# A SwiGLU block's down-projection by seven block products instead of eight, in a phase of its own after the gate/up products, on one Trainium2 core

## The chip, the cores and the metric

One core of one Trainium2 chip runs the program. The time is device time in microseconds (us) of one execution. The kernel before was timed three times. A trace of one more execution of it shows what each engine did: PE (TensorE matmuls) with its weight loads PEld, DVE (VectorE), ACT (ScalarE), POOL (GpSimd), and SP, whose queue issues the transfers to and from HBM here.

## What is computed

One layer of an encoder trunk on 2048 + 256 = 2304 tokens of width 1024. Only its last part, the SwiGLU block, is touched:

```python
h = x + mixed @ w_out
gu = rms_norm(h, norm2) @ w_gate_up          # 1024 -> 2 * 2816
gate, up = jnp.split(gu, 2, axis=-1)
return h + (jax.nn.silu(gate) * up) @ w_down  # 2816 -> 1024
```

## The kernel before

All of the block is in `swiglu` (L2520). Every fp32 product is made of three passes with operands split into a high and a low part (`triple`, L83: high by high, high by low, low by high), so each 128-row piece of a product is three matmuls. A high part is a cast on ACT, a low part is a subtraction on DVE.

The 2304 tokens are taken in NG = 3 groups of 768. For each group the 2816 hidden channels are taken in NC = 11 pairs of 128, so there are NQ = 33 rounds; round q belongs to group g = q // 11 and is round c = q % 11 of it. A round has two **gate/up runs**, `run(2q)` for the gate and `run(2q + 1)` for the up half. A run is the product (256 channels by 1024) times (1024 by 768 tokens), made with Strassen's scheme in Winograd's form: both sides are cut into 2 x 2 blocks, and seven block products (STEPS) take the place of eight. A step is 4 x 3 = 12 matmuls of 384 columns, a run is 84.

- The weights' four raw blocks (A11, A12, S3, A22) are fetched by SP (`bring_w`), each as soon as the matching step of the run two runs earlier has freed its place. POOL makes the four sums (`sums(s)`), ACT casts them in two parts (`weight_high`), DVE makes the low parts (`weight_low(s, 0)` and `(s, 1)`). There is one set of these tiles for the gate and one for the up half.
- During a run ACT copies the first product out of PSUM (`copy_first`) and DVE combines the seven products (`second`, `third`, four `corner`s). The four banks are used again within the run: step 5 of steps 0 to 6 may start only when DVE has made U2 in `second(s)`, step 6 only after corner C11.
- After the gate run ACT applies silu (`bend`); after each corner of the up run POOL multiplies (`temper`, four of 128x384).
- In rounds 2 to 7 of groups 0 and 1, sums of the next group's tokens are made as well, in **pieces**, two in a round through one buffer: SP fetches four tiles (`bring_piece`), POOL does four small operations (`sum_piece`), SP stores them (`store_piece`). Each fetch waits for the landing of the previous store.
- The **lowering** of a round, `lower(q)`, is the plain product of its 256 x 768 activations with 256 rows of w_down: 12 outputs of 128x512, each 2 x 3 matmuls of 512 columns, 72 in all. PE does it one round late, between the two runs of the next round. DVE adds each output into `h`, kept in SBUF (`add`, L3033).

So PE's order is run(2q), lower(q-1), run(2q+1). Each engine's queue is one list written out by hand, and each engine works through its own in order; the waits are on semaphores.

## Time and profile before

| | |
|---|---|
| median of 3 executions | 2821.93 us (2817.18 to 2825.1) |
| the profiled execution | 2825.88 us; its span 2824.1 us |
| mean granted clock of PE over the span | 0.988 |
| PE busy | 2729.8 us (97%) |
| DVE, ACT, POOL busy | 1897.3, 1227.0, 1028.6 us |
| the SwiGLU block | about 1282 us to 2824 us of the span |

A matmul's busy time overlaps that of the next one, since they are pipelined; what a matmul costs is the distance between the starts of two. An instruction's idle time and its releaser say what it waited for.

### The profile page before, as it was taken

The page shows a single profiled execution, that of the slowest core. Times are in us where ns is not written, and L with a number is a line of the kernel's source. Part 1 is how long each engine was busy: PE and PEld are TensorE (multiplying, and loading weights), DVE is VectorE, ACT ScalarE, POOL GpSimd, SP SyncE. Part 2 cuts the span into 40 slices and gives each one's busy share as a digit, 9 for nine tenths or more (in the row PEclk, how much of TensorE's full clock was granted, in tenths as well). Part 3 has the DMA queues.
Part 4 walks back from the last instruction along what each step waited for, and adds up shares of the span by engine and source line. Part 5 has one row for each costly group of instructions (what it writes and reads, how often), then busy time and mean ns, then how long its engine had stood idle before and what let it go on. Part 6 is the DMA issues. An engine that isn't in the chain of part 4 may idle for free.

```text
span 2824.1 us, 38126 instructions
## 1 busy us (share of the span) xinstructions
PE 2729.8 (97%) x14180; PEld 2472.8 (88%) x14180; DVE 1897.3 (67%) x2611; ACT 1227.0 (43%) x1937; POOL 1028.6 (36%) x887
## 2 busy tenths in 40 slices
PE   6989999999998999999999999999999999999999
PEld 5878889888887888878999999899999989999998
DVE  6765676778567787767666666766666676566665
ACT  5564654444547787864232323332222333232321
POOL 1123121233212454465353534344544434343422
PEclk8999999999999999999999999999999999999999
DMA  6476997876897454444223221723332262222221
GB/s 217 140 253 199 295 251 242 281 216 181 228 255 200 118 140 125 135 153 154 86 86 94 86 86 57 246 64 94 87 97 90 72 211 91 68 72 64 71 69 67
DMA packets 388480, 405.30 MB, mean 144 GB/s; under 512 B 46270, under 2 KB 323390, under 8 KB 388007
## 3 DMA queue, kind: packets, MB, share of 16 engines
q1 hardware_dynamic: 358728, 322.50, 38.8%
q0 software_dynamic: 29568, 80.36, 8.8%
q8 instruction: 114, 1.87, 0.3%
q14 instruction: 70, 0.57, 0.1%
HBM read 292.14 MB, written 110.64 MB: 143 GB/s over the span
## 4 chain that ended last, share of the span: by engine, by line
PE 87%; DVE 5%; DMA 4%; ACT 2%; issue 2%; POOL 0%; SPq 0%; DVEq 0%; POOLq 0%; ACTq 0%
PE ff_banks L85 11%; PE ff_banks L87 11%; PE ff_banks L86 11%; PE ff_down L85 7%; PE ff_down L86 7%; PE ff_down L87 7%; PE pr_acc L85 4%; PE pr_acc L86 4%; PE pr_acc L87 4%; PE pr_gen L85 3%; PE pr_gen L87 3%; PE pr_gen L86 2%; PE am_mix L85 2%; PE am_mix L87 2%; PE am_mix L86 2%
## 5 line engine op out<-in xcount | busy, mean ns | idle before, releaser
L2788 POOL TENSOR_TENSOR ff_alo_raw<-ff_alo_raw,ff_silu 128x384 f32<-128x384 f32 x132 | 196.7, 1490 | 695.3 <-DVE ff_alo_raw L3011 621.7
L3033 DVE TENSOR_TENSOR ff_h<-ff_h,ff_down 128x512 f32<-128x512 f32 x396 | 264.0, 683 | 157.3 <-PE ff_down L87 154.6
L85 PE MATMUL pr_acc<-pr_xhi,pr_whi 128*128 128x386 f32 (+1 forms) x864 | 306.9, 355 | 15.2 <-DVE pr_xlo L1465 15.2
L85 PE MATMUL ff_banks<-ff_xhi,ff_ghi 128*128 128x384 f32 x924 | 313.4, 339 | 6.3 <-DVE ff_glo L3021 3.8
L85 PE MATMUL ff_down<-ff_dhi,ff_ahi 128*128 128x512 f32 x792 | 313.0, 395 | 3.5 <-issue 3.5
L86 PE MATMUL ff_down<-ff_dlo,ff_ahi 128*128 128x512 f32 x792 | 313.0, 395 | 0.0
L87 PE MATMUL ff_down<-ff_dhi,ff_alo 128*128 128x512 f32 x792 | 312.7, 395 | 0.0
L87 PE MATMUL ff_banks<-ff_xhi,ff_glo 128*128 128x384 f32 x924 | 312.0, 338 | 0.0
L86 PE MATMUL ff_banks<-ff_xlo,ff_uhi 128*128 128x384 f32 x924 | 311.1, 337 | 0.0
L85 PE MATMUL ff_banks<-ff_xhi,ff_uhi 128*128 128x384 f32 x924 | 310.7, 336 | 0.0
L86 PE MATMUL ff_banks<-ff_xlo,ff_ghi 128*128 128x384 f32 x924 | 310.7, 336 | 0.0
L87 PE MATMUL ff_banks<-ff_xhi,ff_ulo 128*128 128x384 f32 x924 | 310.1, 336 | 0.0
L86 PE MATMUL pr_acc<-pr_xlo,pr_whi 128*128 128x386 f32 (+1 forms) x864 | 297.5, 344 | 0.0
L87 PE MATMUL pr_acc<-pr_xhi,pr_wlo 128*128 128x386 f32 (+1 forms) x864 | 296.0, 343 | 0.0
L2885 ACT CAST ff_ahi<-ff_alo_raw 128x384 fp32r<-128x384 f32 x132 | 67.8, 514 | 396.4 <-POOL ff_alo_raw L2788 396.2
L85 PEld LDWEIGHTS pr_acc<-pr_xhi,pr_whi 128*128 128x128 f32 x864 | 166.6, 193 | 27.2 <-DVE pr_xlo L1465 17.9
L85 PEld LDWEIGHTS ff_down<-ff_dhi,ff_ahi 128*128 128x128 f32 x792 | 148.5, 187 | 39.3 <-issue 4.4
L85 PEld LDWEIGHTS ff_banks<-ff_xhi,ff_ghi 128*128 128x128 f32 x924 | 173.8, 188 | 8.0 <-DVE ff_glo L3021 4.8
L87 PEld LDWEIGHTS ff_down<-ff_dhi,ff_alo 128*128 128x128 f32 x792 | 148.4, 187 | 36.3
L86 PEld LDWEIGHTS ff_down<-ff_dlo,ff_ahi 128*128 128x128 f32 x792 | 148.5, 188 | 34.7
L85 PEld LDWEIGHTS ff_banks<-ff_xhi,ff_uhi 128*128 128x128 f32 x924 | 173.4, 188 | 2.2 <-DVE ff_ulo L3021 0.8
L86 PEld LDWEIGHTS ff_banks<-ff_xlo,ff_uhi 128*128 128x128 f32 x924 | 173.4, 188 | 1.4
(305 smaller groups left out, 6500.1 us busy)
## 6 DMA issues: line engine op xcount, KB each, us to landing
ff_glo_raw<-w_gate_up SPq DMA_DIRECT2D x132, 256.0 KB, 3.0
ff_ulo_raw<-w_gate_up SPq DMA_DIRECT2D x132, 256.0 KB
ff_dlo_raw<-w_down SPq DMA_DIRECT2D x66, 512.0 KB, 4.4
pr_raw<-w_in SPq DMA_DIRECT2D x108, 256.0 KB, 6.1
f_dram<-fi_out POOLq DMA_DIRECT2D x32, 512.0 KB, 3.9
fs_a<-f_dram SPq DMA_DIRECT2D x32, 512.0 KB, 8.4
pr_xs<-x SPq DMA_DIRECT2D x18, 512.0 KB, 6.3
xkeep_dram<-pr_xs SPq DMA_DIRECT2D x18, 512.0 KB, 4.8
```

The lines of the kernel that those rows point to most:

```text
L85: pe.matmul(out, still[0], moving[0], start=start, stop=False)
L86: pe.matmul(out, still[0], moving[1], start=False, stop=False)
L87: return pe.matmul(out, still[1], moving[0], start=False, stop=stop)
L2788: pool.tensor_tensor(block(prod, c), block(prod, c), silu[c][:], ALU.mult).then_inc(tempered, 1)
L2885: act.copy(block(ahi, c), block(prod, c)).then_inc(a_high, 1)
L3033: dve.tensor_tensor(h[j][:, o], h[j][:, o], down(v), ALU.add).then_inc(added, 1)
```

## The change

Only `swiglu` and two scratch tensors in HBM change. The hidden activations are no longer lowered round by round. A group now has two phases.

**Phase one** is the 22 gate/up runs, back to back. PSUM is now eight banks of one tensor, and even and odd runs use different halves. When a round's four activation blocks are made (in `acts[q % 2]`), DVE makes four sums of them (`act_sums`, 128x384 each) and SP stores the seven blocks to HBM (`store_act`, 1.38 MB). In group 0, rounds 2 to 7, w_down is made ready too, once for all groups: SP fetches a pair of its row tiles (`bring_pair`, 1 MB), DVE makes four sums of 128x512 (`down_sums(q, 0)` and `(q, 1)`), SP stores them (`store_pair`, 1 MB). Eleven pairs are spread over these six rounds.

**Phase two** lowers the whole group: `lower(g)` runs seven block products (P1, P2, P6, P5, P7, P3, P4), each over all 11 rounds' channels, that is NI = 77 steps. A step is 3 x 3 = 9 matmuls of 512 columns. Its operands come from HBM through a ring of five slots: 256 KB of w_down or its sums and 192 KB of activations, cast on ACT (`ring_high`), subtracted on DVE (`ring_low`). A slot is refilled when PE has fed on it five steps earlier. The tokens of the next group (seven tiles of 768 KB) are fetched during phase two, between steps 11 and 29. POOL adds products into tiles of h, DVE finishes them (`finish`) and SP stores half rows of y.

```diff
+        def act_sums(q):
+            held = acts[q % 2]
+            dve.wait_ge(tempered, 4 * q + 4)
+            dve.tensor_tensor(held[:, S1], held[:, S3], held[:, A22], ALU.add).then_inc(a_summed, 1)
+            dve.wait_ge(a_summed, 4 * q + 1)
...
+        def down_sums(q, odd):
...
+            dve.wait_ge(draw_in, 16 * (n + 1))
...
+            dve.tensor_tensor(t1, b12, b11, ALU.subtract).then_inc(d_summed, 1)
...
+        def bring_ring(g, i):
...
+            if i >= RING:
+                sp.wait_ge(fed, step_of(g, i - RING) + 1)
...
+            sp.dma_start(din[slot][:], src).then_inc(ring_in[slot], 16)
...
+            sp.dma_start(ain[slot][:], act_dram[g, STILL[p], k]).then_inc(ring_in[slot], 16)
...
+        def lower(g):
+            for i in range(NI):
+                p, k, slot = i // NC, i % NC, i % RING
+                if k == 0:
+                    bank_free(g, p)
+                pe.wait_ge(part_low, 2 * step_of(g, i) + 2)
+                for j in range(NT):
+                    tok = slice(j * P, (j + 1) * P)
+                    last = triple(pe, lowered_in(p, j), (ahi[slot][:, tok], alo[slot][:, tok]), (dhi[slot][:], dlo[slot][:]), k == 0, k == NC - 1)
+                last.then_inc(fed, 1)
...
+        def ring_high(g, i):
+            slot = i % RING
+            act.wait_ge(ring_in[slot], ring_value(g, i))
+            act.copy(dhi[slot][:], din[slot][:]).then_inc(part_high, 1)
+            act.copy(ahi[slot][:], ain[slot][:]).then_inc(part_high, 1)
...
 (vector, main)
+                if c:
+                    act_sums(q - 1)
+                down_sums(q, 0)
+                if q:
                     weight_low(2 * q + 1, 0)
+                second(2 * q)
...
+                down_sums(q, 1)
                 s = 2 * q + 1
+                if q + 1 < NQ:
                     weight_low(s + 1, 0)
+                second(s)
...
                 if c == NC - 1:
+                    act_sums(q)
+                    lower(g)
```

The order of the instructions moves at three places that matter below.

**DVE, start of an even round-half.** Before, in group 0 around round 2: the additions into h with the low parts of the weights (L3021) between them, then `second` of the up run (ff_u from ff_r and the banks).

```order
L3021 TENSOR_TENSOR ff_ulo<-ff_ulo_raw,ff_uhi 128x1536
L3033 TENSOR_TENSOR ff_h_187<-ff_h_187,ff_down 128x512
L3033 TENSOR_TENSOR ff_h_188<-ff_h_188,ff_down 128x512 x2
L3021 TENSOR_TENSOR ff_ulo<-ff_ulo_raw,ff_uhi 128x2048
L3033 TENSOR_TENSOR ff_h_189<-ff_h_189,ff_down 128x512 x2
L3033 TENSOR_TENSOR ff_h_190<-ff_h_190,ff_down 128x512 x2
L2990 TENSOR_TENSOR ff_u_202<-ff_r_201,ff_banks 128x384
```

Now, in round 3 of group 0: the four activation sums of the round before (L3122 to L3127), the four sums of a w_down pair (L3138 to L3143), the first low part of the up half's weights (L3149), and only then `second(2q)` (L3088, L3090).

```order
L3122 TENSOR_TENSOR ff_act_185<-ff_act_185 128x384
L3124 TENSOR_TENSOR ff_act_185<-ff_act_185 128x384
L3125 TENSOR_TENSOR ff_act_185<-ff_act_185 128x384
L3127 TENSOR_TENSOR ff_act_185<-ff_act_185 128x384
L3138 TENSOR_TENSOR ff_dsum<-ff_draw 128x512
L3139 TENSOR_TENSOR ff_dsum<-ff_draw 128x512
L3141 TENSOR_TENSOR ff_dsum<-ff_draw,ff_dsum 128x512
L3143 TENSOR_TENSOR ff_dsum<-ff_dsum,ff_draw 128x512
L3149 TENSOR_TENSOR ff_ulo<-ff_ulo_raw,ff_uhi 128x1536
L3088 TENSOR_TENSOR ff_u_192<-ff_r_191,ff_banks 128x384
L3090 TENSOR_TENSOR ff_v_193<-ff_u_192,ff_banks 128x384
```

The low part of the up half's weights has moved from behind `second(2q)` to before it, and eight new operations stand ahead of both.

**SP, the same place.** Before: store of a piece, fetch of the next, the gate half's weights.

```order
L2659 DMA xsum_dram<-ff_piece 128x4x128
L2651 DMA ff_piece<-xt_dram 128x128 x4
L2620 DMA ff_glo_raw<-w_gate_up 128x4x128 x4
L2659 DMA xsum_dram<-ff_piece 128x4x128
L2666 DMA ff_dlo_raw<-w_down 128x1024 x2
```

Now, from the late piece's store of one round to the second pair of the next:

```order
L2710 DMA xsum_dram<-ff_piece 128x4x128
L2702 DMA ff_piece<-xt_dram 128x128 x4
L2723 DMA ff_draw<-w_down 128x2x1024
L2669 DMA ff_glo_raw<-w_gate_up 128x4x128
L2734 DMA act_dram<-ff_act_186 128x7x384
L2669 DMA ff_glo_raw<-w_gate_up 128x4x128
L2730 DMA dsum_dram<-ff_dsum 128x4x512
L2669 DMA ff_glo_raw<-w_gate_up 128x4x128 x2
L2710 DMA xsum_dram<-ff_piece 128x4x128
L2723 DMA ff_draw<-w_down 128x2x1024
```

The fetch of a w_down pair stands behind a piece's store and the four fetches of the next piece.

**DVE, the turn from phase one to phase two** (there is no such place before). Behind the last corners of round 10 stand its activation sums, and then the ring's first step:

```order
L3109 TENSOR_TENSOR ff_act_185<-ff_v_193,ff_banks 128x384
L3122 TENSOR_TENSOR ff_act_185<-ff_act_185 128x384
L3124 TENSOR_TENSOR ff_act_185<-ff_act_185 128x384
L3125 TENSOR_TENSOR ff_act_185<-ff_act_185 128x384
L3127 TENSOR_TENSOR ff_act_185<-ff_act_185 128x384
L3178 TENSOR_TENSOR ff_dlo_202<-ff_dlo_raw,ff_dhi_197 128x512
L3180 TENSOR_TENSOR ff_alo_217<-ff_alo_raw,ff_ahi_212 128x384
```

The low parts that PE's first lowering step needs come behind the sums, which wait for POOL's last multiplication. POOL's own order is as before: four multiplications of the round, the late piece, four sums for the up half's weights, the early piece, four sums for the gate half's.

## Rows read from the trace of the kernel before

**Rows 1.** The page: busy times, and two lines of the 40 slices.
```profile
PE 2729.8 (97%) x14180; PEld 2472.8 (88%) x14180; DVE 1897.3 (67%) x2611; ACT 1227.0 (43%) x1937; POOL 1028.6 (36%) x887
...
PEclk8999999999999999999999999999999999999999
...
GB/s 217 140 253 199 295 251 242 281 216 181 228 255 200 118 140 125 135 153 154 86 86 94 86 86 57 246 64 94 87 97 90 72 211 91 68 72 64 71 69 67
```

**Rows 2.** Groups of instructions: line, engine, tiles, count; busy us, mean ns; idle before.
```profile
L85 PE MATMUL ff_banks<-ff_xhi,ff_ghi 128*128 128x384 f32 x924 | 313.4, 339 | 6.3 <-DVE ff_glo L3021 3.8 <-ACT ff_r L2875 2.1 <-DVE ff_xlo L3057 0.4
L85 PE MATMUL ff_down<-ff_dhi,ff_ahi 128*128 128x512 f32 x792 | 313.0, 395 | 3.5 <-issue 3.5
...
L3033 DVE TENSOR_TENSOR ff_h<-ff_h,ff_down 128x512 f32<-128x512 f32 x396 | 264.0, 683 | 157.3 <-PE ff_down L87 154.6
...
L2906 ACT CAST ff_dhi<-ff_dlo_raw 128x1024 fp32r<-128x1024 f32 x66 | 68.9, 1048 | 31.6 <-DMA ff_dlo_raw<-w_down 31.6
L2885 ACT CAST ff_ahi<-ff_alo_raw 128x384 fp32r<-128x384 f32 x132 | 67.8, 514 | 396.4 <-POOL ff_alo_raw L2788 396.2
```

**Rows 3.** PE's timeline: start, us; twelve matmuls apart in a run, twelve in the lowering.
```profile
1554.79 0.34 PE L87 MATMUL ff_banks<-ff_xhi,ff_glo 128*128 128x384 f32 x1
...
1556.87 0.33 PE L87 MATMUL ff_banks<-ff_xhi,ff_glo 128*128 128x384 f32 x1
...
1565.58 0.39 PE L87 MATMUL ff_down<-ff_dhi,ff_alo 128*128 128x512 f32 x1
...
1568.38 0.39 PE L87 MATMUL ff_down<-ff_dhi,ff_alo 128*128 128x512 f32 x1
```

**Rows 4.** DVE's timeline: corner and low parts, the last one beside POOL's sums.
```profile
1593.22 0.55 DVE L3011 TENSOR_TENSOR ff_alo_raw<-ff_u,ff_banks 128x384 f32<-128x384 f32 x1
1593.68 2.29 DVE L3021 TENSOR_TENSOR ff_glo<-ff_glo_raw,ff_ghi 128x2048 fp32r<-128x2048 f32 x1
...
1598.29 1.21 DVE L3025 TENSOR_TENSOR ff_dlo<-ff_dlo_raw,ff_dhi 128x1024 fp32r<-128x1024 f32 x1
...
1599.88 0.54 DVE L3015 TENSOR_TENSOR ff_alo<-ff_alo_raw,ff_ahi 128x384 fp32r<-128x384 f32 x1
...
1618.33 2.76 DVE L3021 TENSOR_TENSOR ff_ulo<-ff_ulo_raw,ff_uhi 128x1536 fp32r<-128x1536 f32 x1
```

**Rows 5.** POOL's timeline: multiplication, first and last of four sums, piece, contended sum.
```profile
1591.15 1.01 POOL L2788 TENSOR_TENSOR ff_alo_raw<-ff_alo_raw,ff_silu 128x384 f32<-128x384 f32 x1 [15.41 <-DVE ff_alo_raw L3011]
...
1604.62 1.30 POOL L2759 TENSOR_TENSOR ff_ulo_raw<-ff_ulo_raw 128x512 f32<-128x512 f32 x1
...
1608.73 1.29 POOL L2765 TENSOR_TENSOR ff_ulo_raw<-ff_ulo_raw 128x512 f32<-128x512 f32 x1
1610.70 0.46 POOL L2776 TENSOR_TENSOR ff_piece<-ff_piece 128x128 f32<-128x128 f32 x1 [0.68 <-POOL ff_ulo_raw L2765]
...
1619.56 2.69 POOL L2765 TENSOR_TENSOR ff_glo_raw<-ff_glo_raw 128x512 f32<-128x512 f32 x1
```

**Rows 6.** SP's timeline: a piece's store, and the fetch that waits for it.
```profile
1604.57 0.37 SPq L2659 DMA_DIRECT2D xsum_dram<-ff_piece  x1
1606.86 1.76 SPq L2651 DMA_DIRECT2D ff_piece<-xt_dram  x4
```

**Rows 7.** Transfers of the SwiGLU block: count, KB each, median us from issue to landing.
```profile
ff_dlo_raw<-w_down SPq DMA_DIRECT2D x64, 512.0 KB, 4.4
ff_glo_raw<-w_gate_up SPq DMA_DIRECT2D x127, 256.0 KB, 3.0
...
y<-ff_h SPq DMA_DIRECT2D x18, 512.0 KB, 2.7
...
ff_xlo_raw<-xsum_dram SPq DMA_DIRECT2D x8, 768.0 KB, 7.3
```

**Rows 8.** PE's timeline around a gap at the block's start.
```profile
1291.37 0.34 PE L87 MATMUL ff_banks<-ff_xhi,ff_glo 128*128 128x384 f32 x1
1293.77 0.53 PE L85 MATMUL ff_banks<-ff_xhi,ff_ghi 128*128 128x384 f32 x1 [2.07 <-ACT ff_r L2875]
...
1297.30 0.36 PE L87 MATMUL ff_banks<-ff_xhi,ff_glo 128*128 128x384 f32 x1
```

More of the change, by code:

```diff
@@ new lines, in swiglu, with same_banks, bank, before_on @@
+    first = [at(f"first{j}", [P, 512], 45184 + 2048 * j) for j in range(NT)]
+    second_sum = [at(f"second{j}", [P, 512], 51328 + 2048 * j) for j in range(NT)]
+    out = [at(f"out{i}", [P, 512], 57472 + 2048 * i) for i in range(YRING)]
+    banks = r.ps("banks", [P, 8, 512])
+    def same_banks(s):
+        return s % 2 == 0 or s == 1
+    def bank(s, b):
+        return banks[:, (4 if same_banks(s) else 0) + b, 0:HT]
+    def before_on(s):
+        return None if s in (0, 3) else s - 1 if s in (1, 2) else s - 2
@@ new lines, in bring_h @@
+        def bring_h(g, p):
+            half, n = FINISH_AT[p]
+            for j in range(NT):
+                f = finish_number(g, p, j)
+                t, slot = GT * g + NT * half + j, f % YRING
+                if p == FINISH[0] and j == 0:
+                    for s in range(2):
+                        q = NC * (g + 1) - 1 - s
+                        sp.wait_ge(act_out[q % 2], 16 * (q // 2 + 1))
+                if f >= YRING:
+                    sp.wait_ge(stored[slot], 16 * (f // YRING))
+                sp.wait_ge(h_out[t % 2], 16 * (t // 2 + 1))
+                sp.dma_start(out[slot][:], h_dram[t, :, 512 * n:512 * n + 512]).then_inc(h_in[slot], 16)
@@ L2686, in ahead_weights, with store @@
+        def store(g, p):
+            half, n = FINISH_AT[p]
+            for j in range(NT):
+                f = finish_number(g, p, j)
+                sp.wait_ge(finished, f + 1)
+                sp.dma_start(y[GT * g + NT * half + j, :, 512 * n:512 * n + 512], out[f % YRING][:]).then_inc(stored[f % YRING], 16)
         def ahead_weights():
@@ L2696, in ahead_rows @@
                 bring_x(0, x)
+        def lower(g):
+            for i in range(RING - 1, NI):
+                p, k = i // NC, i % NC
+                bring_ring(g, i)
+                if g < NG - 1 and i >= NC and i % 3 == 0 and (i - NC) // 3 < 7:
+                    bring_x(g + 1, ORDER[(i - NC) // 3])
+                if k == 0 and p in FINISH:
+                    bring_h(g, p)
+                if k == 9 and p - 1 in FINISH:
+                    store(g, p - 1)
+            store(g, P4)
         def main(close):
@@ L2787, in temper, with raise_out @@
             pool.wait_ge(bent, 4 * q + 1 + TURN[c])
-            pool.tensor_tensor(block(prod, c), block(prod, c), silu[c][:], ALU.mult).then_inc(tempered, 1)
+            block = acts[q % 2][:, HELD[c]]
+            pool.tensor_tensor(block, block, silu[c][:], ALU.mult).then_inc(tempered, 1)
             pool.wait_ge(tempered, 4 * q + n + 1)
+        def raise_out(g, p):
+            for j in range(NT):
+                f = finish_number(g, p, j)
+                pool.wait_ge(h_in[f % YRING], 16 * (f // YRING + 1))
+                if p == P2:
+                    pool.wait_ge(kept, NT * g + j + 1)
+                else:
+                    pool.wait_ge(summed, sum_number(g, P7 if p == P4 else P5, j))
+                held = (second_sum if p in (P7, P3) else first)[j]
+                pool.tensor_tensor(out[f % YRING][:], out[f % YRING][:], held[:], ALU.add).then_inc(raised, 1)
+                pool.wait_ge(raised, f + 1)
         def ahead_weights():
@@ L2797, in main @@
             for q in range(NQ):
+                g, c = q // NC, q % NC
                 if q:
@@ L3162, in main @@
-            for v in range(NV):
-                add(NQ - 1, v)
+                third(s)
+                for b in (C22, C21, C12):
+                    corner(s, b)
+                if q == 0:
+                    keep_row(1)
+                if c == NC - 1:
+                    act_sums(q)
+                    lower(g)
         return ahead, main
```

499 lines of the change are left out of this document (247 added, 252 removed).

## The prediction, made before the changed kernel ran

> **What bounds the kernel now.** I read the page first. PE is busy 97% of the span at nearly full clock, the next engine, DVE, 67% [rows 1]. So time can only be won by giving PE less to do, and a wait that PE doesn't have today is paid in full. The grouped rows tell how little PE waits in the block: 6.3 us in all before the 924 first matmuls of the gate runs' triples, 3.5 us before the 792 of the lowering [rows 2]. Then the timeline, for what a matmul costs. In a run, twelve matmuls take 1556.87 - 1554.79 = 2.08 us, in the lowering 1568.38 - 1565.58 = 2.80 us, or 0.233 us each [rows 3]. A step of a run is thus 2.08 us, a run (84) 14.6 us, a lowering (72) 16.8 us, a round 46.0 us. The important thing is not in these rows but in their order: today a lowering stands between any two runs of a kind, so from the end of run s to the start of run s + 2 there are 14.6 + 16.8 = 31.4 us, in which POOL, ACT and DVE make run s + 2's weights ready in the one set of tiles that run s has just freed.
>
> **What the change takes away.** Per group 7 x 11 x 9 = 693 matmuls of 512 columns for 11 x 72 = 792: 297 fewer over three groups, at 0.233 us: **-69.3 us**. Casts and low parts for the ring cost ACT and DVE more work in phase two, but there is room (below).
>
> **What it adds to a round.** The 31.4 us shrink to the one run of 14.6 us. I go through a round by the clock, with t = 0 at the start of run(2q). Durations: corner 0.55, DVE on two SBUF operands 0.54 (384 columns), 1.21 (1024), 2.29 (2048), so by interpolation 0.67 (512) and 1.75 (1536) [rows 4]; POOL's multiplication 1.01, its four weight sums 1608.73 + 1.29 - 1604.62 = 5.4, a piece operation 0.46 (four with gaps 2.2) [rows 5]. One more thing is seen there: while POOL's sum at 1619.56 took 2.69 us instead of 1.3, DVE's low part of 1536 columns beside it took 2.76 instead of 1.75 [rows 4, 5]. The two engines' operations on SBUF pairs exclude each other, so where they meet their times add.
>
> *A plain round.* Last corner of the run before at 0.65, POOL's last multiplication until 1.75. Now POOL's sums for the up half (5.4) and DVE's four activation sums (4 x 0.54 = 2.2) meet: both done at 1.85 + 7.6 = 9.45. DVE's first low part of the up weights needs those sums and now stands ahead of `second`: until 11.25. U2 at 11.85. PE wants it for step 5, at 5 x 2.08 = 10.4. Stall **1.4 us**. Everything else is in time: the gate half's sums start at the end of run(2q), its low part is done some 7.3 us into run(2q + 1), 3 us before that run's step 5. There are 17 plain rounds with a round before them in their group (3 in group 0, 4 in group 1, 10 in group 2): **+24 us**. From both sides: nothing, if POOL's and DVE's meeting costs only half and a multiplication is a little early; 3 each, if it meets more.
>
> *A round after a late piece* (rounds 3 to 8 of group 1, round 8 of group 0: 7). POOL's sums start 2.2 later, behind the piece. Stall 1.4 + 2.2 = 3.6: **+25 us**; bounds 2 and 5.5 each.
>
> *A round with w_down pairs* (rounds 3 to 7 of group 0). Here SP's queue decides. The late piece is summed beside the activation sums, done at about 5.6. Its store is then issued, the next piece's fetches follow 1606.86 - 1604.57 = 2.3 later (they wait for the landing) and take 1.76 to issue [rows 6]: 9.7. Only then is the pair's fetch issued. The trace has no 1 MB fetch; two of 512 KB issued together land 4.4 us after issue [rows 7], so with the second issue some 4.8, and behind the pieces' traffic I take 5.0: 14.7. Four sums of 128x512 (4 x 0.67): 17.4. Low part: 19.2. U2: 19.8. Stall 9.4, and 0.8 more in the next rounds, since the up run's last corner is then late too. In the second half, run(2q)'s step 5 ends at about 22, only then is A22 of the gate weights refetched (3.0 us [rows 7]), POOL's sums meet the second pair's sums, and U2 of run(2q + 1) comes at 35.7 against 34.4 wanted: 1.3. Last, PE's clock: after a gap of 2.4 us eleven matmuls took 3.53 us instead of 1.93, the lower of the two levels, 1.2 GHz: 1.6 us more [rows 8]. A gap of 9 us should cost at least that. Per round 9.4 + 0.8 + 1.3 + 1.6 = 13.1, four times; round 7, with one pair, 11.8; round 2, whose first pair is fetched early but whose sums stand in the same line (12.15 + 1.75 + 0.55 = 14.5 against 10.4, and 1.3 later), 5.4. Sum **+69 us**; bounds 35 (a stall of 6 each and no clock) and 90.
>
> By the Trainium skill (DMA: Bandwidth & Descriptors, Anatomy of one DMA) a transfer takes 2.0 us plus its bytes at 436 GB/s, so that 1 MB would take an estimated 4.4 us. By that the pair lands 0.6 us earlier, the sum is 3 us lower. The page gives it for the other kind of queue, and no row here has such a fetch alone, so I keep 5.0.
>
> **The turn into phase two.** PE's first lowering step needs the low parts of ring step 0, which stand on DVE behind round 10's activation sums, which wait for POOL's last multiplication: 1.85 + 2.2 + 0.67 + 0.54 and semaphores = 5.4 us after the end of the run. PE has nothing else queued. With the clock's 1.6: 7.0, three times: **+21 us**; bounds 13 and 26. The turn back costs nothing: weights and rows of the next group are ready while PE lowers.
>
> **Phase two itself.** A step is 9 x 0.233 = 2.10 us and moves 448 KB: 218 GB/s, below the 295 that a fortieth of the span reached [rows 1]. The ring gives a slot 4 x 2.10 = 8.4 us from being freed to being wanted. It needs: two issues (0.8), landing of the second (3.0 [rows 7] to 3.5), two casts on ACT (384 columns 0.51, 1024 1.05, so 512 0.62 [rows 2]: 1.15), the last low part 0.54, semaphores 0.2: 5.7 to 6.2. Slack 2.2 us. DVE works 1.21 of 2.10, ACT 1.15. So mostly no wait. What eats the slack: 768 KB of next tokens every third step in groups 0 and 1, seven times (7.3 us to landing alone [rows 7]; with the ring 343 GB/s), their low parts of 1.75 on DVE, the finishing additions (3 x 0.68 [rows 2]). I take 5 to 6 us for each of the first two groups, 4 for the last: **+15 us**; bounds 4 and 60, where the upper one is 15% over 231 steps less what overlaps.
>
> Here the Trainium skill (DMA: Bandwidth & Descriptors, Specifications) has about 358 GB/s as HBM's limit for one core. By that 343 would just pass and the loads of tokens would cost nothing; by the profile's 295 they'd want 16% more time over some 19 steps, 6 us a group. No row decides it.
>
> **The end.** After PE's last matmul DVE has three additions, not one (0.69 each), before the last store (2.7 us [rows 7], as now): **+1.4 us**.
>
> **Sum.** -69.3 + 24 + 25 + 69 + 21 + 15 + 1.4 = +86. The profiled execution took 2825.9 us, 4 above the median of the three; against the median the forecast is 2821.9 + 86 = **2908 us**.
>
> **Rivals.**
> - *A, the forecast*, chance 0.55, its own range 2865 to 2950: the added operations stand in the way in phase one, most in group 0.
> - *B, the other side*, 0.09: the preparation hides. Place: U2 of the even runs. It decides if DVE has U2 by 10.4 us also in the pair rounds, that is, if the pair's fetch were issued some 9 us earlier than by SP's list. Then only the turns remain: -69.3 + 21 + 1.4 = -47, 2775 us. For it speaks DVE's load of 67% [rows 1]; against it the order of the queues.
> - *C*, 0.16: the pair chain and the turns are as computed, but the 24 plain and piece rounds are in time and the lowering nearly (5): -69.3 + 69 + 21 + 5 + 1.4 = +27, 2849 us. It takes only 1.4 to 3.6 us of earliness in POOL.
> - *D*, 0.14: the ring can't keep pace. It decides from a cycle of 10.5 us (five steps) on. At 12.5 us a step takes 2.5: 231 x 0.4 = 92 in place of 15, 2985 us. For it: landings of 7.3 us in this very block [rows 7]. Against: those are 768 KB in bunches.
> - *E*, 0.06: as C, but the pairs cost 40: -2, about 2820 us, no change to be seen.
>
> Within 0.3% (8 us) is about what a measurement can tell here from no change. B and some of E are faster: 0.11; same: 0.05; slower 0.84. The range from 2835 to 2995 leaves out B, E and the far ends of A and D.
>
> **What would show it.** In the changed kernel: starts of matmuls 0.233 us apart in phase two, and phase two about 162 to 170 us a group; PE idle before the even runs' step 5, about 1.4 us in group 2, 3.6 in group 1's rounds 3 to 8, 9 in group 0's rounds 3 to 7, with a group 0 phase one longer than group 2's by some 70 us; the granted clock low after these; a gap of 5.4 us ahead of each lowering. I am wrong if PE waits before other steps (weights late at step 0 or 1, say), if the ring's low parts release PE again and again in phase two, or if the even runs flow through.

## The result, and the profile after

The changed kernel takes **2919.2 us** (median of four, 2912.6 to 2924.4) against 2823.5 us for the kernel before (median of four), timed beside it: a ratio of **1.034, 95% interval 1.0325 to 1.0356**. It is slower, by 95.7 us. The page of its profiled execution (span 2922.6 us), to lay beside [rows 1]:

```profile
PE 2709.2 (93%) x13883; PEld 2441.6 (84%) x13883; DVE 1926.4 (66%) x2718; ACT 1338.4 (46%) x2210; POOL 1073.0 (37%) x923
...
PEclk8999999999999999999888999999999999999999
...
GB/s 210 144 265 195 304 248 227 281 202 189 248 244 141 134 148 118 141 130 178 211 188 174 131 249 264 183 118 130 151 119 200 285 228 108 113 110 128 155 240 226
```

PE has 297 matmuls less, as wanted, but its busy time fell only 20.6 us and its share from 97% to 93%. Besides the first, three fortieths have a lower clock: they hold group 0's rounds 3 to 7. The grouped rows (L3088 is `second`, L3180 the ring's last low part) show where PE waits; [rows 2] had 6.3 and 3.5 us in the first two places:

```profile
L85 PE MATMUL ff_banks<-ff_xhi,ff_ghi 128*128 128x384 f32 x924 | 325.7, 352 | 87.6 <-DVE ff_u L3088 84.3
...
L85 PE MATMUL ff_banks<-ff_dhi,ff_ahi 128*128 128x512 f32 x693 | 280.9, 405 | 41.1 <-DVE ff_alo L3180 40.7
...
L85 PE MATMUL ff_banks<-ff_xhi,ff_uhi 128*128 128x384 f32 x924 | 311.3, 337 | 5.5 <-DVE ff_u L3088 4.3
```

Nearly all of it is in the places that the prediction names: U2 of the even runs, and the ring's low parts. Of the 41.1 us in front of the lowerings' matmuls 16.7 are the three turns, and 24.4 come up inside the lowerings, in 36 stalls. Round 4 of group 0 shows how U2 comes late. Its even run starts at 1428.11. SP's timeline, then DVE's with the four activation sums done at 1434.2, then PE's:

```profile
1434.57 0.37 SPq L2710 DMA_DIRECT2D xsum_dram<-ff_piece  x1
1436.87 1.77 SPq L2702 DMA_DIRECT2D ff_piece<-xt_dram  x4
1438.67 0.43 SPq L2723 DMA_DIRECT2D ff_draw<-w_down  x1
...
1433.52 0.70 DVE L3127 TENSOR_TENSOR ff_act<-ff_act 128x384 f32<-128x384 f32 x1
1444.70 0.69 DVE L3138 TENSOR_TENSOR ff_dsum<-ff_draw 128x512 f32<-128x512 f32 x1 [10.48 <-DMA ff_draw<-w_down]
...
1447.24 1.75 DVE L3149 TENSOR_TENSOR ff_ulo<-ff_ulo_raw,ff_uhi 128x1536 fp32r<-128x1536 f32 x1
1448.91 0.55 DVE L3088 TENSOR_TENSOR ff_u<-ff_r,ff_banks 128x384 f32<-128x384 f32 x1
...
1449.51 0.69 PE L85 MATMUL ff_banks<-ff_xhi,ff_ghi 128*128 128x384 f32 x1 [10.75 <-DVE ff_u L3088]
```

Read it backwards: PE waits 10.75 us for U2, U2 stands behind the low part, the low part behind the pair's sums, and DVE did nothing for 10.48 us ahead of those, since the pair was fetched only after the piece. Behind this wait PE's matmuls start 0.32 us apart and no longer 0.17, at a granted clock of 0.50 of 2.4 GHz: the lower level, for twelve matmuls here.

The stretches of PE's phases, each with PE's busy time and its granted clock (rounds 3 to 7 of group 0; rounds 3 to 8 of group 1; group 2's runs; then the three lowerings, and last the 46 us of the first in which the next group's tokens are fetched):

```profile
core 0: us, PE busy (x) PEld busy (x) DVE busy (x) ACT busy (x) POOL busy (x), PEclk, DMA share, GB/s
...
1384.00:1600.00 216.00, 158.38 (x838) 155.54 (x837) 111.82 (x147) 47.58 (x50) 105.09 (x101) 0.87 0.59 192
1968.00:2170.00 202.00, 184.58 (x1010) 182.37 (x1009) 106.08 (x132) 57.23 (x60) 138.85 (x117) 0.96 0.43 131
2413.00:2750.00 337.00, 326.24 (x1851) 322.44 (x1851) 217.76 (x247) 103.14 (x115) 176.84 (x124) 1.00 0.38 113
1700.00:1879.00 179.00, 168.32 (x695) 131.25 (x696) 117.39 (x179) 87.29 (x157) 23.92 (x16) 0.98 0.79 257
2235.00:2413.00 178.00, 166.92 (x692) 129.88 (x693) 117.21 (x177) 87.12 (x157) 23.55 (x16) 0.99 0.79 258
2749.00:2918.00 169.00, 165.44 (x693) 130.96 (x693) 104.67 (x171) 76.80 (x149) 17.98 (x12) 0.98 0.76 240
...
1720.00:1766.00 46.00, 42.73 (x181) 33.12 (x179) 25.54 (x40) 21.89 (x40) 4.59 (x3) 1.00 0.93 316
```

The lowering's matmuls want 693 x 0.2333 = 161.7 us. From their first matmul on they take 178, 178 and 168. PE's stalls there are short, and the rows show two kinds. The stall at 1732.39 has no part of POOL's in it: ACT's cast came late, at 1730.53, since the activations asked for at 1722.56, behind a fetch of tokens, took 7.9 us to land (3.9 at the median). The stall at 1735.86 is behind POOL's three additions into h, beside which DVE's low parts take 1.63 and 1.78 us for 0.55 and 0.69. PE's timeline, ACT's, DVE's, POOL's:

```profile
1732.39 0.50 PE L85 MATMUL ff_banks<-ff_dhi,ff_ahi 128*128 128x512 f32 x1 [0.86 <-DVE ff_alo L3180]
1735.86 0.50 PE L85 MATMUL ff_banks<-ff_dhi,ff_ahi 128*128 128x512 f32 x1 [1.11 <-DVE ff_alo L3180]
...
1730.53 0.62 ACT L3030 CAST ff_dhi<-ff_dlo_raw 128x512 fp32r<-128x512 f32 x1 [2.19 <-DMA ff_alo_raw<-act_dram]
...
1731.18 0.69 DVE L3178 TENSOR_TENSOR ff_dlo<-ff_dlo_raw,ff_dhi 128x512 fp32r<-128x512 f32 x1 [2.06 <-ACT ff_dhi L3030]
1731.79 0.55 DVE L3180 TENSOR_TENSOR ff_alo<-ff_alo_raw,ff_ahi 128x384 fp32r<-128x384 f32 x1
...
1734.17 1.63 DVE L3180 TENSOR_TENSOR ff_alo<-ff_alo_raw,ff_ahi 128x384 fp32r<-128x384 f32 x1
1735.73 1.78 DVE L3178 TENSOR_TENSOR ff_dlo<-ff_dlo_raw,ff_dhi 128x512 fp32r<-128x512 f32 x1
...
1732.21 4.75 POOL L2898 TENSOR_TENSOR ff_out<-ff_out,ff_first 128x512 f32<-128x512 f32 x3 [35.38 <-ACT ff_first L3040]
```

And the landings that answer to [rows 7]:

```profile
act_dram<-ff_act SPq DMA_DIRECT2D x33, 1344.0 KB, 6.1
ff_alo_raw<-act_dram SPq DMA_DIRECT2D x231, 192.0 KB, 3.9
...
ff_draw<-w_down SPq DMA_DIRECT2D x11, 1024.0 KB, 6.4
...
ff_xlo_raw<-xsum_dram SPq DMA_DIRECT2D x8, 768.0 KB, 6.6
```

For sums by phase I take, here and below, each run's and each lowering's length from its first matmul's start to the next one's, less 14.61 or 161.7 us. "Block" is the span's end less the start of the block's first matmul (1282.48 before, 1281.45 after). "Pair" is rounds 2 to 7 of group 0, "piece" the seven rounds after a late piece, "plain" the other rounds from 1 on, "turns" the gaps ahead of the lowerings. In y2, y4, y5 and y6 the pairs lie in other rounds, but the columns count the same ones.

| kernel | median us | ratio (95%) | block | pair | piece | plain | turns | lowerings |
|---|---|---|---|---|---|---|---|---|
| before | 2823.5 | 1 | 1541.6 | | | | | |
| changed | 2919.2 | 1.034 (1.0325-1.0356) | 1641.2 | 76.9 | 31.2 | 13.7 | 17.2 | 16.7, 16.5, 6.6 |
| x1_pair_early | 2889.7 | 1.024 (1.0227-1.0257) | 1610.6 | 49.6 | 28.7 | 14.0 | 17.4 | 16.0, 16.4, 7.5 |
| x2_u2_first | 2892.2 | 1.025 (1.0233-1.0267) | 1610.0 | 65.1 | 20.6 | 8.4 | 19.0 | 15.1, 14.1, 6.8 |
| x3_no_pairs | 2862.5 | 1.015 (1.0133-1.0167) | 1578.9 | 20.0 | 29.6 | 14.3 | 17.4 | 14.7, 15.1, 6.9 |
| x4_turn | 2908.1 | 1.031 (1.0291-1.0322) | 1629.7 | 78.2 | 27.3 | 14.0 | 0.2 | 20.0, 19.5, 9.5 |
| x5_no_tokens | 2906.1 | 1.029 (1.0275-1.0309) | 1621.1 | 77.6 | 29.0 | 12.1 | 17.1 | 9.1, 8.7, 6.5 |
| x6_ring4 | 2967.5 | 1.051 (1.0493-1.0523) | 1683.8 | 77.2 | 27.4 | 14.0 | 17.4 | 31.7, 36.3, 19.1 |
| y1_both_first | 2880.2 | 1.020 (1.0182-1.0213) | 1599.6 | 67.9 | 13.8 | 1.6 | 17.1 | 15.2, 15.3, 8.0 |
| y2_candidate | 2850.6 | 1.010 (1.0082-1.0115) | 1571.3 | 26.2 | 19.4 | 13.8 | 0 | 19.8, 22.0, 8.4 |
| y3_tokens8 | 2925.6 | 1.037 (1.0351-1.0382) | 1646.1 | 75.3 | 30.4 | 14.0 | 17.9 | 19.4, 21.3, 7.1 |
| y4_all | 2836.6 | 1.005 (1.0036-1.0067) | 1557.1 | 24.2 | 4.7 | 9.7 | 0 | 23.5, 24.6, 9.7 |
| y5_smooth | 2815.7 | 0.998 (0.9966-0.9991) | 1538.1 | 23.0 | 5.2 | 9.7 | 0 | 17.7, 16.9, 4.8 |
| y6_last | 2797.6 | 0.992 (0.9903-0.9928) | 1518.6 | 22.3 | 2.3 | 10.6 | 0 | 7.2, 14.6, 0.9 |

The medians are of four executions or more, the last six columns are of one execution, the profiled one. The two don't always agree: against the changed kernel x5's block is 20.1 us shorter and its median 13.1, x3's 62.3 and 56.8, x6's 42.6 longer and its median 48.2, x2's 31.2 shorter and its median 27.0. For the others the difference is under 3 us.

### The profile page after: what moved, and what is told of

Same layout as the page of the kernel before. It is cut to its first block and busy times, and to the rows that moved or that the text cites. A ratio compares the mean times of both kernels' runs of the same rounds, so it can differ in the third digit from the quotient of the medians.

```text
span 2922.6 us, 38287 instructions
## 1 busy us (share of the span) xinstructions
PE 2709.2 (93%) x13883; PEld 2441.6 (84%) x13883; DVE 1926.4 (66%) x2718; ACT 1338.4 (46%) x2210; POOL 1073.0 (37%) x923
## 5 line engine op out<-in xcount | busy, mean ns | idle before, releaser
L85 PE MATMUL pr_acc<-pr_xhi,pr_whi 128*128 128x386 f32 (+1 forms) x864 | 306.3, 354 | 13.9 <-DVE pr_xlo L1465 13.9
L85 PE MATMUL ff_banks<-ff_dhi,ff_ahi 128*128 128x512 f32 x693 | 280.9, 405 | 41.1 <-DVE ff_alo L3180 40.7
L3178 DVE TENSOR_TENSOR ff_dlo<-ff_dlo_raw,ff_dhi 128x512 fp32r<-128x512 f32 x231 | 170.4, 738 | 177.3 <-ACT ff_dhi L3030 176.7
L3030 ACT CAST ff_dhi<-ff_dlo_raw 128x512 fp32r<-128x512 f32 x231 | 143.4, 621 | 293.6 <-DMA ff_alo_raw<-act_dram 290.1
L87 PE MATMUL ff_banks<-ff_dhi,ff_alo 128*128 128x512 f32 x693 | 275.9, 398 | 0.0
L86 PE MATMUL ff_banks<-ff_dlo,ff_ahi 128*128 128x512 f32 x693 | 275.9, 398 | 0.0
L2885 POOL TENSOR_TENSOR ff_act<-ff_act,ff_silu 128x384 f32<-128x384 f32 x132 | 195.6, 1482 | 158.8 <-DVE ff_act L3109 151.4
L3149 DVE TENSOR_TENSOR ff_glo<-ff_glo_raw,ff_ghi 128x1536 fp32r<-128x1536 f32 x66 | 134.5, 2038 | 162.0 <-POOL ff_glo_raw L2861 162.0
L85 PEld LDWEIGHTS ff_banks<-ff_dhi,ff_ahi 128*128 128x128 f32 x693 | 131.8, 190 | 89.6 <-DVE ff_alo L3180 40.5
L86 PEld LDWEIGHTS ff_banks<-ff_xlo,ff_ghi 128*128 128x128 f32 x924 | 180.9, 196 | 0.1
L87 PEld LDWEIGHTS ff_banks<-ff_xhi,ff_glo 128*128 128x128 f32 x924 | 180.5, 195 | 0.0
```

The costliest lines, as they stand in the source:

```text
L85: pe.matmul(out, still[0], moving[0], start=start, stop=False)
L86: pe.matmul(out, still[0], moving[1], start=False, stop=False)
L87: return pe.matmul(out, still[1], moving[0], start=False, stop=stop)
L2885: pool.tensor_tensor(block, block, silu[c][:], ALU.mult).then_inc(tempered, 1)
L3030: act.copy(dhi[slot][:], din[slot][:]).then_inc(part_high, 1)
L3149: dve.tensor_tensor(wlo[p][:, o], wraw[p][:, o], whi[p][:, o].bitcast(F32), ALU.subtract).then_inc(w_low, 1)
```

## The experiments

**The pair earlier.** All edits of the x runs are to the changed kernel, one thing each. First, the fetch that U2 hangs on, at the end of the round before:

```diff
-                bring_pair(q, 0)
...
+                if q >= FIRST_PAIR:
+                    bring_pair(q + 1, 0)
                 store_piece(q, 1)
```

> Edit: on SP the fetch of the next w_down pair stands ahead of the late piece's store instead of behind the next piece's fetches; DVE's order is untouched. Theory 1 (the queues' order sets the waits): the pair has landed before DVE asks for it, so U2 in rounds 3 to 7 of group 0 comes at about 17 us of the round in place of 21.4 (POOL's sums and DVE's eight operations still exclude each other), each of these stalls falls from about 11 to 6.5 us: 22 us faster than the changed kernel, about 2897 us. Theory 2 (traffic: 8.7 MB a round in group 0 make the landings long, whatever the order): 0 to 5 us faster. Theory 3 (POOL and DVE are simply full in these rounds, waits only move): also under 5.

The median is 29.5 us lower and the block 30.6 us shorter, of it 27 in the pair rounds: the forecast was 22 for the whole. In round 4 DVE has the pair at 1423.3, right behind the activation sums, and PE waits 5.2 us instead of 10.75. What is late next is the meeting of two engines. DVE's timeline, then POOL's:

```profile
1424.15 1.78 DVE L3142 TENSOR_TENSOR ff_dsum<-ff_draw 128x512 f32<-128x512 f32 x1
1425.85 1.78 DVE L3144 TENSOR_TENSOR ff_dsum<-ff_draw,ff_dsum 128x512 f32<-128x512 f32 x1
1427.66 1.64 DVE L3146 TENSOR_TENSOR ff_dsum<-ff_dsum,ff_draw 128x512 f32<-128x512 f32 x1
1430.53 2.04 DVE L3152 TENSOR_TENSOR ff_ulo<-ff_ulo_raw,ff_uhi 128x1536 fp32r<-128x1536 f32 x1 [1.22 <-POOL ff_ulo_raw L2864]
...
1423.76 1.61 POOL L2858 TENSOR_TENSOR ff_ulo_raw<-ff_ulo_raw 128x512 f32<-128x512 f32 x1
```

A sum of 128x512 takes DVE 0.69 us alone (1444.70 above) and 1.78 beside POOL's; POOL's takes 1.61 in place of 1.29.

**U2 ahead of the low part.** In every even run:

```diff
                 down_sums(q, 0)
-                if q:
-                    weight_low(2 * q + 1, 0)
                 second(2 * q)
...
-                    weight_low(2 * q + 1, 1)
+                    weight_low(2 * q + 1, 0)
                 third(2 * q)
                 corner(2 * q, C22)
...
+                else:
+                    weight_low(2 * q + 1, 1)
```

> Edit: DVE makes U2, V and corner C11 of the gate run before the up weights' first low part, and corner C22 before the second; activation sums and w_down sums stay ahead. Theory 1: PE's stall before step 5 goes in all plain rounds (14 us measured in the changed kernel) and piece rounds (31), and shrinks by 1.7 in each of the five late pair rounds and by 2 or so in round 2, since the low part and POOL's sums no longer stand ahead of U2: about 53 us faster, 2866 us. Theory 3 (POOL and DVE full, the wait moves to the low parts at the up run's start): under 20 us faster, and PE waits before step 0 or 1 of the up runs instead.

27 us in the median and 31 in the block, instead of 53. The even runs' waits are gone outside group 0, but waits of 1 to 3 us have come up before step 5 of the up runs, where there were few: the gate weights' low part stands ahead of U2 there just the same, and it is later now. PE's timeline, DVE's and POOL's in such a round of group 1:

```profile
2040.63 0.44 PE L85 MATMUL ff_banks<-ff_xhi,ff_uhi 128*128 128x384 f32 x1 [2.65 <-DVE ff_u L3088]
...
2038.35 1.76 DVE L3149 TENSOR_TENSOR ff_glo<-ff_glo_raw,ff_ghi 128x1536 fp32r<-128x1536 f32 x1 [8.82 <-POOL ff_glo_raw L2861]
...
2032.87 1.29 POOL L2855 TENSOR_TENSOR ff_glo_raw<-ff_glo_raw 128x512 f32<-128x512 f32 x1 [3.94 <-DMA ff_glo_raw<-w_gate_up]
```

The chain behind it is the fetch of the gate weights, which has the 1.38 MB activation store ahead of it (6.1 us to landing, above); no run moved that store alone. **Both halves** was the next run: the same exchange in the up run as well.

> Edit: as x2 in the gate run, and the same in the up run: second, corner C11, then the next gate weights' first low part, third, C22, then the second low part. Theory 1 (what was ahead of U2 in DVE's list set the wait): the up runs' stalls that x2 left or brought (8 us in plain rounds, 21 in piece rounds) go nearly all, since the low parts are wanted only at the next run's start: about 25 us faster than x2, 2867 us. Theory 3 (POOL is full, its sums come too late in any order): the wait moves on to steps 0 and 1 of the runs, and it is under 10 us faster than x2.

Plain rounds fall from 13.7 to 1.6 us and piece rounds from 31.2 to 13.8. So the plain rounds' term was one position in DVE's list, twice, and more than half of the piece rounds' too. The block is 41.6 us shorter than the changed kernel's. Against x2 the median fell 12.0 us, between the 25 of the forecast and the rival's 10: in the piece rounds of group 1 some 1.5 us before the up run's step 5 and 0.7 to 2.1 in the even run have stayed.

**No pairs.** This one leaves the making of w_down's sums out (no fetch, sum or store; the lowering reads w_down's own blocks in their place).

```diff
         n = 2 * (q - FIRST_PAIR) + odd
-        return n if 0 <= n < NC else None
+        return None
```

> Leaves out: the eleven fetches, sums and stores of w_down pairs; phase two reads raw blocks of w_down in place of the sums, so y is not the product. Theory 1: rounds 2 to 7 of group 0, which cost 77 us over 29.2 each, cost what the same rounds of group 1 cost (about 25): 50 us faster, 2869 us. Phase two is unchanged within 1 us a group. If the pairs' cost were mostly PE's clock or something else in group 0 (the weights' traffic, the pieces), the gain would be well under 40.

The median falls 56.8 us (50 expected); 62 us of block go, 57 of them in the pair rounds. What is left there, 20.0 us in six rounds, is 3.3 each, somewhat less than a piece round's 4.5. The pairs' own price is thus 57 us; the 69 of the forecast held the piece's share too.

**The turn.** Ring steps 0 to 2 ahead of the last activation sums on DVE, two more fetches ahead of the store on SP:

```diff
                 if c == NC - 1:
+                    ring_low(g, 1)
+                    ring_low(g, 2)
                     act_sums(q)
                     lower(g)
```

> Edit: at the turn DVE makes the low parts of ring step 0 before the last corners, those of steps 1 and 2 before the activation sums; SP fetches ring steps 4 and 5 before it stores the last activations. Theory 1: the gap before each lowering (5.9, 6.0, 5.3 us) and the lower clock behind it (1.6 us) go: 18 to 20 us faster, about 2900 us. Rival: the ring isn't filled by then, since steps 5 and 6 are fetched behind the 1.4 MB store, and a stall of 3 to 5 us comes at step 4 to 6: 5 to 8 us faster only.

The gaps are gone (17.2 to 0.2 us), but the lowerings lose 9 us more, although fewer of their matmuls run at the lower clock (3.5 us of it for some 6.8): PE now waits 1.54 us before 1692.14, at the lowering's second step, and 1.86 before 1705.60, where the ring's later steps are late. About half of the turn's price came back (11.1 us in the median, 11.5 of block, of 17.2 and the clock's 6.8; the forecast was 18 to 20, the rival's 5 to 8); the rest had been cover for the ring.

**The ring.** Two runs: one leaves out the fetching and casting of groups 1 and 2's tokens (fetched at ring steps 12 to 30; their runs use group 0's), the other has four slots for five.

```diff
-                if g < NG - 1 and i >= NC and i % 3 == 0 and (i - NC) // 3 < 7:
-                    bring_x(g + 1, ORDER[(i - NC) // 3])
```

> Leaves out: the fetch, casts and low parts of the next group's tokens during phase two, so groups 1 and 2 use group 0's tokens. Edit is on the changed kernel. Theory 1 for the lowering (each 768 KB of tokens delays the ring's landings by more than its slack): phase two of groups 0 and 1, now 16.7 and 16.5 us over 161.7, falls to the third group's 6.6: 20 us faster, about 2899 us. Rival (POOL's three 512-column additions block DVE's low parts, and it is they that stall the ring): under 8 us faster.

```diff
-    RING, YRING = 5, 6
+    RING, YRING = 4, 6
```

> Edit: a ring of four slots, not five. Read from the changed kernel's trace, a slot's way (two issues 0.8, landing 3.9, two casts 1.1, low part 0.6) takes about 6.5 us, which 4 x 2.10 = 8.4 covers and 3 x 2.10 = 6.3 does not quite. So a step becomes (6.5 + 2.1) / 4 = 2.15 and every burst of other transfers is paid in full: some 25 us more in each group, 75 in all, about 2995 us. If the five-slot ring's waits came from DVE or ACT and not from the way's length, four slots would cost under 20.

Without tokens the first two lowerings lose 9.1 and 8.7 us, against 16.7 and 16.5: some 7.7 us a group is the tokens' fetches, casts and low parts together (1.5 of it, in group 0, is a longer stretch at the lower clock behind the turn). Of 72 ring activations asked for during a lowering, 11 take over 6 us to land with tokens, and one without. What is left is 2 to 3 us more than group 2's 6.5, and stalls of 2.9 us stand at ring steps 67 to 69, beside POOL's last additions and its sums of the next group's weights. The median fell by 13.1 us only, between the 20 of the forecast and the rival's 8. With four slots the lowerings lose 47 us more (48 in the median), not 75. The ring is indeed the limit of phase two: one slot is worth 47 us, and at five it's just deep enough between bursts, not under them.

**Tokens farther apart.** At every eighth ring step instead of every third (the expectation below says fourth; in the changed kernel it's every third).

> The changed kernel with one edit: the next group's tokens are fetched at every eighth ring step instead of at every fourth, with the casts moved to match. Nothing is left out. My theory: the lowering of groups 0 and 1 costs 16.7 and 16.5 us over its matmuls against 6.6 in group 2, which has no token fetches; leaving the tokens out gave back 7.7 us a group, because each 768 KB burst meets a ring that has just lost its slack. With twice the distance the ring has its slack back at the next burst, so most of that comes back: the lowerings at 9 to 11 us, 12 to 14 us less in all, about 2906 us. Rival: the total of bytes counts, not their spacing, and the lowering stays within 2 us a group of the changed kernel: 2915 to 2920 us.

It missed: the lowerings lose 8 us more, and the median is 2925.6 for some 2906, above the rival's range too. But the run doesn't show that spacing is worthless. With these step numbers a token's fetch falls together with three tiles of h. SP's timeline there, and PE's 12 us later:

```profile
1784.58 1.28 SPq L2680 DMA_DIRECT2D ff_xlo_raw<-xsum_dram  x1
1785.90 1.38 SPq L2770 DMA_DIRECT2D ff_out<-h_dram  x3
...
1796.90 0.78 PE L85 MATMUL ff_banks<-ff_dhi,ff_ahi 128*128 128x512 f32 x1 [2.73 <-DVE ff_alo L3180]
```

That is 1.5 MB at once ahead of the ring's next step. So spacing and coincidence changed together, and the run tells nothing of either alone.

**Towards a better version.** The y runs but y3 build on each other. y2_candidate has the exchange of y1, the turn, and the pairs spread over rounds 2 to 9, at most one in most rounds:

```diff
-        n = 2 * (q - FIRST_PAIR) + odd
-        return n if 0 <= n < NC else None
+        order = [(2, 0), (3, 0), (4, 0), (5, 0), (6, 0), (7, 0), (7, 1), (8, 0), (8, 1), (9, 0), (9, 1)]
+        return order.index((q, odd)) if (q, odd) in order else None
```

> Edit: y1's order, x4's turn, and the eleven w_down pairs spread over rounds 2 to 9 of group 0 (one in a round, two in rounds 7 to 9), their sums behind the gate run's last corner (or the up run's), their fetch behind the activations' store and no longer behind a piece, their store behind the up weights' second fetch. Theory 1: phase one comes near 29.3 us a round everywhere (5 to 15 us over it in all), the turns cost nothing, the lowering 49 us over its matmuls as in x4: 2821.9 - 69.3 + 10 + 49 + 1.4 = about 2813 us, a little faster than the kernel before. Theory 2 (traffic) or 3 (POOL full) would leave 20 to 40 us in group 0 and it would be slower than the kernel before: 2835 to 2855.

2850.6 us for 2813 expected, within the rival's 2835 to 2855. Rounds 2 to 7 fell to 26.2, but rounds 8 and 9, which have pairs now, and round 10 behind them lose 5 to 6 each, and the lowerings 50. y4_all adds the orders below (and `copy_first` ahead of a weights' cast on ACT, a pair list from round 1, and y3's token spacing):

```diff
+                sum_piece(q, 1)
                 for n, b in enumerate((C11, C22, C21, C12)):
                     temper(q, n, b)
-                sum_piece(q, 1)
...
+            o = slice(0, 4) if part == 0 else slice(4, 7)
+            sp.dma_start(act_dram[q // NC, o, q % NC].rearrange("b p t -> p b t"), acts[q % 2][:, o]).then_inc(act_out[q % 2], 16)
```

> Everything that the runs so far point to, on the changed kernel; nothing is left out. Both of the even run's late operands first; the pair sums spread over nine rounds of group 0, none of them in the rounds where the ring's first blocks and the late pieces meet; the turn's first weights made ahead; the activations stored in two transfers; the late piece's sum ahead of POOL's multiplications; tokens at every eighth ring step. The version before it took 2850.6 us, with stalls of 26 us in pair rounds, 19 in piece rounds, 14 in plain ones and 50 in the lowerings. My theory: these are queue order and can be moved off; 15 us of the piece rounds, 20 of the pair rounds, 10 of the two late plain rounds and 12 of the lowering go: about 2790 us, faster than the kernel before. Rival: POOL is the limit in the pair rounds and the ring in the lowering, whatever the order, so that stalls only change places: 2830 us or more, not faster than the kernel before.

2836.6 us for 2790 expected: the rival's side again (2830 or more). In groups 1 and 2 every run now flows (0.1 us a round, in piece rounds too). Group 0 keeps some 4 us a round (7.6 in round 9), and the lowerings are at their worst but for the four-slot ring, 57.8: the coinciding bursts came along. So y5_smooth cuts a token fetch into four of 192 KB, one at every second ring step, and puts the h tiles one at a time into the steps between (the first two low parts of the next group's weights move from the turn into the lowering as well):

```diff
-                if k == 0 and p in FINISH:
-                    bring_h(g, p)
+                j, odd = divmod(k - (1 - p % 2), 2)
+                if odd == 0 and 0 <= j < NT and p in FINISH:
+                    bring_h(g, p, j)
```

> The version before it (2836.6 us) with the lowering's side traffic spread out; nothing is left out. There, and in the run that moved the tokens to every eighth ring step, each long stall of the lowering (2.4 to 2.9 us) came at a step where a 768 KB token fetch stood in the queue beside three output tiles of 256 KB, and the spacing could not show its effect. Here a token fetch goes in four parts of 192 KB at every second ring step, an output tile in the ring steps between, one at a time, so that no ring block has more than 256 KB ahead of it; and the two low parts of the next group's weights move from the turn into the lowering. My theory: bursts, not the total of bytes, make the lowering stall, so its 23.5, 24.6 and 9.7 us over the matmuls fall to about 10, 10 and 7 us; the time comes to 2805 to 2812 us, faster than the kernel before. Rival: the total of bytes (or the sharing between DVE and POOL) sets it, the lowering gets back less than 8 us in all, and the time stays at 2828 us or more.

18.4 us of the lowerings' 57.8 came back, the time is 2815.7. That's short of the forecast of 2805 to 2812, but far from the rival's 2828: the same bytes, smaller pieces. Against x4, which has the same turn and the tokens of the changed kernel, it's 9.6 us of 49.0. The low parts moved in the same run, so the share of the pieces alone isn't shown. Two of the longest stalls left in group 1's lowering, 2.0 us (11 us into it) and 2.6 (at its end), have their causes in the rows: a ring step asked for 3.8 us late behind the activation store, and POOL's weight sums beside DVE's low parts. The last run changes these orders, and moves the two low parts of the next group's weights to the seventh and tenth ring step:

```diff
 (SP, group 0)
+                    bring_w(2 * q + 2, A22)
                     store_act(q - 1, 1)
                     bring_pair(q, 0)
...
 (SP, turn)
                     bring_ring(g, RING)
+                    bring_ring(g, RING + 1)
                     store_act(q, 0)
...
 (DVE, up run)
                 corner(s, C11)
+                down_sums(q, 0)
```

> The version before it (2815.7 us, 0.9979 of the kernel before) with three orders changed; nothing is left out. In group 0 SP's queue fetches the next gate weights ahead of the 1 MB pair, where the pair stood before them, and the pair's sums stand behind the odd run's U2 and first corner on DVE; at each turn two more ring steps are asked for ahead of the last activations' store (the stall 10.9 us into the lowering of groups 0 and 1 follows a ring step that was asked for 3.8 us late); and the two low parts of the next group's weights run at the seventh and tenth ring step, where POOL is idle. My theory: the eight rounds of group 0 that lose 3.5 to 3.9 us each lose 1 us or less (20 us back, if POOL keeps up), and the lowering gets back 3 us in each of three groups: 2787 to 2797 us. Rival: in group 0 the pair's fetch and sums now come in the odd run's way, U2 or the weights' low part of the next run is late instead, and less than 6 us come back there: 2802 to 2810 us.

2797.6 us, **0.9916 (0.9903 to 0.9928) of the kernel before**: 0.8% faster than it, and clear of the interval. The forecast was 2787 to 2797. The reasons are not those expected. The lowerings gave 16.7 us (9 expected; which of the two edits there gave it isn't separated), group 0's rounds almost nothing (3 of 20): PE's waits for the gate weights' low part fell from 11.1 to 5.1 us, those for U2 stayed (13.9 and 14.1). The grouped waits of PE in this kernel's block, us in total, times, longest:

```profile
PE ff_banks L85 <- DVE ff_alo L3202: 15.2, 21, 3.6
...
PE ff_banks L85 <- DVE ff_u L3110: 14.1, 9, 4.8
...
PE ff_banks L85 <- DVE ff_glo L3171: 5.1, 7, 1.0
```

## Why the prediction was right, and which terms were off

The forecast was 2908 us (2835 to 2995) and slower; 2919 came. By its own steps, in the profiled executions, where the block grew by 99.6 us against the +86 of the sum:

- **Fewer matmuls, -69.3**: PE's cadence in phase two is 0.232 to 0.233 us, as said, and 693 matmuls a group ran.
- **Pair rounds, +69**: 76.9. The place, the chain and the shape (5.4 in round 2, 13.1 in rounds 3 to 6, 11.8 in round 7) came as written: 6.3, 15.2, 13.9, 14.5, 14.6, 12.4. In round 4, counted from the run's start, the piece is done at 6.4 for 5.6 (POOL's last multiplication ended 1.5 later than I had it, since DVE's low part of 2048 held POOL), the pair is asked for at 10.6 for 9.7, it lands 6.0 after that for 5.0, U2 starts at 20.8 for 19.3. The Trainium skill's figure (DMA: Bandwidth & Descriptors, Anatomy of one DMA), an estimated 4.4 us for 1 MB, is not what this queue shows in this traffic: 6.4 at the median over eleven. How the price is made, x1 and x3 tell: one fetch moved takes 27 us off, and with the pairs left out 20.0 us stay. So some 30 us are left that the pairs cost beyond that fetch; x1's rows have the sums beside POOL's for them, and no run separates it. The clock's 1.6 us a round was 1.3 to 2.3 in rounds 3 to 7 (the gap of 2.4 us that it comes from is from start to start; idle were 2.07).
- **Rounds after a late piece, +25**: 31.2, or 4.5 each for 3.6. **Plain rounds, +24**: 13.7, or 0.8 each for 1.4 (about 0.45 in most, 1.5 to 1.8 in four). The mechanism is right: U2 behind the low part, released by DVE; putting U2 first in both runs (y1) takes 12.1 us of the 13.7 off. The size isn't: I let DVE's and POOL's times simply add (7.6 us for 5.4 and 2.2), from one row in which DVE's operation was 1536 columns long. With DVE's short sums POOL gives way little, 1.48 to 1.67 us for 1.29, and DVE a lot, 0.55 to 1.53; since POOL's sums are the longer chain, their length matters, 6.4 us (the last section's rows) and not 7.6.
- **Turns, +21**: gaps of 5.9, 6.0 and 5.3, for 5.4, and behind them the first fourteen matmuls of the three lowerings take 6.8 us more than 0.233 each, nearly all of it the lower clock (0.427 us apart): 24.0.
- **Phase two itself, +15**: this is the mis-sized term. The lowerings lose 39.8 us, or 33 without the clock's 6.8. I had 5 to 6 us a group for tokens and additions together; the tokens alone are up to 7.7 (x5). What I had left out is what POOL does to DVE here: POOL's additions into h and its weight sums at the group's end come in groups of 4.75 us and more, and a pair of DVE's low parts, which alone needs 1.21 of 2.10 us, then takes 3.3. The ring's slack of 2.2 us is gone after two such steps. This is read off the rows; no run takes POOL's operations out. The bounds (4 and 60) held the term. But one of the prediction's own signs of being wrong did come: the ring's low parts release PE again and again in phase two, and groups 0 and 1 take 178 us there, not 162 to 170. The forecast stands in spite of it, since the term was small in the sum. Against the Trainium skill's 358 GB/s for HBM (same page, Specifications), by which the tokens would have been free: they weren't, though smaller pieces of the same bytes cost less (y5), so the burst ahead of a ring step counts. The rate of 257 to 258 GB/s over the phase doesn't show it; the 46 us of the token fetches do, with 316 GB/s and the 16 DMA engines busy for 0.93 of the time.
- **The end, +1.4**: three additions of 1.9 us in all for one of 0.69, but the last store lands 0.4 us sooner (2.2 for 2.6): 0.8.
- Not in the sum: the block before already lost 18.9 us, of which 11.0 lie outside the first two rounds and are part of the numbers above. With them: -69.3 + 76.9 + 31.2 + 13.7 + 17.2 + 39.8 - 11.0 + 0.8 = 99.3, against 99.6.

Term by term the forecast was off by +7.9 (pairs), +6.2 (piece), -10.3 (plain), +21.0 (turns and lowering together), -0.6 (end) and -11.0 (what the kernel before loses as well): 13.2 in all, of the 13.6 between 99.6 and 86. That the total came within 14 us is luck in part: terms 35 us too low stood against 22 us too high or left out. Phase one of group 0 is 83 us longer than group 2's, for some 70. The rivals: B (all hidden) and E were far off; C's idea, that plain and piece rounds are in time, is refuted by 45 us of waits there; D's mechanism, the ring as the limit, is real, and x6 shows what one slot less does (47 us), but five slots hold.

Left open: why the pair rounds of y6_last still lose 22 us. Their chain was changed in three of the y runs, each time together with other edits, and none isolates it. Nor was a sixth ring slot tried.

## What to carry to other kernels

Removing PE work from a kernel in which PE hardly waits pays only if the preparation keeps its time: here half the distance between two uses of one buffer (31.4 to 14.6 us) turned work that had been hidden for free into waits, and 2.5% less time wanted on PE became 3.4% more in all. Before giving such a change up, write each wait's chain backwards to the queue position that starts it: orders and the size of single transfers, with no arithmetic changed, took 122 us off the block and made the change worth 0.8%. In a ring fed from memory, count the largest transfer that can stand ahead of one step, and not only the mean rate.
